# Score products of one tile issued as one group, with the order on the other engines changed around them

### Which function is being tuned?

```python
h = rms_norm(x, norm_w)
rq, rk, rv, rg, sq, sk, sv, sg = split(h @ w_in)          # 256 256 512 512 512 128 128 512 columns
# A: retention, 4 heads, chunks of 128, in recurrent form
ro = retention(rotary(rq), rotary(rk), rv)                # (scores * decay) @ v  +  q @ state
ro = group_norm(ro) * ret_norm_w * silu(rg)
# B: sliding-window attention, 8 query heads, 2 key heads of width 64, window 128
q, k = rms_norm(sq, q_norm_w), rms_norm(sk, k_norm_w)
logits = q @ k_band.T / 8 + bias                          # band = previous block and current block
probs = softmax(concat([logits, sink]))[..., :-1]
so = (probs @ v_band) * silu(sg)
out = x + concat([ro, so]) @ w_out
```

### What does the change do?

The two pairs of attention score products and retention's score products of a tile, which contract over 64 rows, are issued one after the other; before, a projection of 128 rows stood between each two. Body before: q k, scores of the current block, v, scores of the previous block, retention gate, retention scores, q of the attention, state. Body after: q k, v, all three kinds of scores, q of the attention, retention gate, state. Retention's scores move to the banks of the two gates, so the gates' projections wait for the mask on VectorE, and retention's scores for the gates' activations of the tile before. On ScalarE the copy of v comes ahead of the exponentials of the current block, and a one-column exponential after the gates has its table loaded there in each of the first 12 tiles. On VectorE both denominators are added and then inverted in one reciprocal, ahead of the second half of the residual. On GpSimd the gate of the attention is divided ahead of retention's mixing. The four last bodies keep their order on TensorE.

```diff
@@ -198,7 +198,7 @@
 
 
         B_QK, B_V, B_SQ, B_SKV, B_RG, B_SG = bank[0], bank[1], bank[0], bank[1], bank[2], bank[3]
-        B_SC, B_SP, B_PS = [bank[6], bank[4]], [bank[5], bank[7]], [bank[6], bank[4]]
+        B_SC, B_SP, B_PS = [bank[6], bank[4]], [bank[5], bank[7]], [bank[2], bank[3]]
         B_KV, B_PR, B_O, B_PV = bank[5], bank[4], [bank[7], bank[6]], [bank[5], bank[7]]
 
         L_SC, L_PS, L_SP, L_PR = [bank[0], bank[1]], [bank[0], bank[1]], [bank[6], bank[4]], bank[7]
@@ -512,18 +512,18 @@
                 project(f, b_skv(f), C_SKV, 256, p_skv)
 
             def proj_rg(t):
-                if t == 0:
-                    pe.wait_ge(v_xT, 2 * LEAD + 2)
-                if 0 < t <= TAIL:
+                if t < TAIL:
+                    pe.wait_ge(v_sT, 2 * t + 1)
+                if t == TAIL:
                     pe.wait_ge(a_gr, t)
                 if t > TAIL:
                     pe.wait_ge(v_ot, 2 * t - 3)
                 project(t, B_RG, C_RG, 512, p_rg)
 
             def proj_sg(t):
-                if t == 0:
-                    pe.wait_ge(a_vb, 3)
-                if 0 < t <= TAIL:
+                if t < TAIL:
+                    pe.wait_ge(v_sT, 2 * t + 2)
+                if t == TAIL:
                     pe.wait_ge(a_gs, t)
                 if t > TAIL:
                     pe.wait_ge(v_ot, 2 * t - 2)
@@ -582,7 +582,14 @@
 
             def ret_scores(t):
                 wait_qkT(pe, t)
-                pe.wait_ge(a_p, n_scores(t) + 2)
+                if t == 0:
+                    pe.wait_ge(v_xT, 2 * LEAD + 2)
+                    pe.wait_ge(a_vb, 3)
+                if 0 < t < TAIL:
+                    pe.wait_ge(a_gr, t)
+                    pe.wait_ge(a_gs, t)
+                if t >= TAIL:
+                    pe.wait_ge(a_p, n_scores(t) + 2)
                 for h in range(4):
                     lo = (h % 2) * 64
                     ins = pe.matmul(b_ps(t)[h % 2][:, (h // 2) * 128:(h // 2 + 1) * 128],
@@ -656,10 +665,8 @@
             def out_part(t, hf, chunks):
 
                 first, last_one = chunks in (ALL, UPPER), chunks in (ALL, LOWER)
-                if first and hf == 0 and t + 1 < TAIL:
+                if first and t + 1 < TAIL:
                     pe.wait_ge(a_p, n_scores(t + 2))
-                if first and hf == 1 and t + 1 < TAIL:
-                    pe.wait_ge(v_sT, 2 * t + 4)
                 if first and hf == 0 and TAIL <= t + 1 < NT:
                     pe.wait_ge(a_gr, t + 2)
                 if first and hf == 1 and TAIL <= t + 1 < NT:
@@ -722,13 +729,13 @@
             for t in range(TAIL):
                 f = t + LEAD
                 proj_qk(f)
+                proj_v(f)
                 scores_cur(t)
-                proj_v(f)
                 if t > 0:
                     scores_prev(t)
-                proj_rg(t)
                 ret_scores(t)
                 proj_sq(f)
+                proj_rg(t)
                 ret_state(t)
                 ret_out(t)
                 proj_skv(f)
@@ -936,9 +943,9 @@
                 cast(n)
             for t in range(NT):
                 f = t + LEAD
-                exps(t, 0)
                 if f < NT:
                     copy_v(f)
+                exps(t, 0)
                 if t > 0:
                     exps(t, 1)
                 if t > 0 and f + 2 < NT:
@@ -963,7 +970,8 @@
                 if t < TAIL:
                     gate_ret(t)
                     gate_swa(t)
-                if t == TAIL - 1:
+                if t < TAIL:
+
                     act.activation(warm[:, :], eps5[:, :], AF.Exp)
             for half in range(2):
                 act.wait_ge(p_tm, half + 1)
@@ -1067,18 +1075,18 @@
                                             ALU.subtract, ALU.mult)
                 ins.then_inc(v_y, 1)
 
-            def denominators(t, g):
-                dve.wait_ge(p_pv, 2 * t + g + 1)
+            def denominators(t):
                 if t == 0:
                     dve.wait_ge(a_es, 1)
-                out = b_pv(t)[g][:, 0:260].rearrange("p (h e) -> p h e", h=4)
                 if t > 1:
                     dve.wait_ge(g_gs, 2 * t - 2)
-                dve.tensor_tensor(den[t % 2][:, g * 4:(g + 1) * 4], out[:, :, 64], esink[:, g * 4:(g + 1) * 4],
-                                  ALU.add).then_inc(v_den, 1)
-                dve.wait_ge(v_den, 2 * t + g + 1)
-                dve.reciprocal(den[t % 2][:, 8 + g * 4:8 + (g + 1) * 4],
-                               den[t % 2][:, g * 4:(g + 1) * 4]).then_inc(v_rec, 1)
+                for g in range(2):
+                    dve.wait_ge(p_pv, 2 * t + g + 1)
+                    out = b_pv(t)[g][:, 0:260].rearrange("p (h e) -> p h e", h=4)
+                    dve.tensor_tensor(den[t % 2][:, g * 4:(g + 1) * 4], out[:, :, 64], esink[:, g * 4:(g + 1) * 4],
+                                      ALU.add).then_inc(v_den, 1)
+                dve.wait_ge(v_den, 2 * t + 2)
+                dve.reciprocal(den[t % 2][:, 8:16], den[t % 2][:, 0:8]).then_inc(v_rec, 1)
 
             def mix_swa(t, g):
                 dve.wait_ge(g_gs, 2 * t + g + 1)
@@ -1195,9 +1203,9 @@
                 if 0 < t < TAIL:
                     residual(t - 1, 0)
                     scale_qk(f)
+                denominators(t)
+                if 0 < t < TAIL:
                     residual(t - 1, 1)
-                denominators(t, 0)
-                denominators(t, 1)
                 if t >= TAIL:
                     residual(t - 1, 0)
                 if t + 1 == NT:
@@ -1256,7 +1264,7 @@
                 pool.tensor_tensor(mixed[:, 0:512], ybuf, gate_r, ALU.mult).then_inc(g_mr, 1)
 
             def gate_den(t, g):
-                pool.wait_ge(v_rec, 2 * t + g + 1)
+                pool.wait_ge(v_rec, t + 1)
                 pool.wait_ge(a_gs, t + 1)
                 if t > 0:
                     pool.wait_ge(v_ms, 2 * t)
@@ -1303,11 +1311,9 @@
                 if t < 2:
                     for n in pieces_of(1, 512 * t):
                         cast(n)
-                if 0 < t < TAIL:
-                    mix_ret(t)
                 gate_den(t, 0)
                 gate_den(t, 1)
-                if t == 0:
+                if t < TAIL:
                     mix_ret(t)
             mix_ret(NT - 1)
 
```

### Where does the old version spend its time?

How to read it: one execution, slowest core, us unless ns; L and a number is a source line. 1 busy time by engine, 2 the same in 40 slices (tenths; PEclk the granted TensorE clock), 3 DMA queues, 4 the chain that set the end, 5 groups by cost and what they waited for, 6 DMA issues and landing times.

```text
span 299.9 us, 7066 instructions; the slowest of 8 cores (296.1 to 299.9 us)
## 1 busy us (share of the span) xinstructions
PE 265.4 (88%) x1734; PEld 130.2 (43%) x1734; DVE 177.0 (59%) x543; ACT 198.0 (66%) x385; POOL 173.3 (58%) x194
## 2 busy tenths in 40 slices
PE   0766979787798999999999999999999997998975
PEld 0623445434253545454545454545454543344431
DVE  0544555526597575758484847584848485575651
ACT  1936348985857767676767676868566689487730
POOL 2126664434893939393938484857574747767830
PEclk9997989999999999999999999999999999899997
DMA  6999999999999776776797865797461525234521
GB/s 166 280 334 311 301 319 327 242 168 278 293 139 250 200 166 205 142 224 129 200 159 175 182 173 171 159 199 157 124 162 57 161 55 160 59 123 120 150 86 70
DMA packets 62983, 55.30 MB, mean 184 GB/s; under 512 B 44288, under 2 KB 46432, under 8 KB 62944
## 3 DMA queue, kind: packets, MB, share of 16 engines
q1 hardware_dynamic: 61888, 53.80, 68.7%
q0 software_dynamic: 1056, 1.05, 2.3%
HBM read 37.14 MB, written 8.39 MB: 152 GB/s over the span
## 4 chain that ended last, share of the span: by engine, by line
PE 65%; DMA 8%; ACT 7%; issue 7%; DVE 6%; POOL 3%; SPq 1%; POOLq 0%; ACTq 0%; DVEq 0%
PE p_b L471 38%; PE p_b L683 16%; DMA s_xs<-x 5%; DMA s_st<-w_in 3%; POOL s_Pbf L1247 3%; PE p_b L551 3%; PE p_b L483 2%; ACT s_w_in_bf L767 1%; PE p_b L636 1%; ACT s_Pff L866 1%; DVE s_w_out_bf L980 1%; PE p_b L639 1%; PE p_b L588 1%; DVE s_ys L1065 1%; PE p_b L602 1%
## 5 line engine op out<-in xcount | busy, mean ns | idle before, releaser
L471 PE MATMUL p_b<-s_w_in_bf,s_xT 128*128 128x512 bf16 (+1 forms) x688 | 150.2, 365 | 6.6 <-DVE s_xT L985 3.1
L471 PEld LDWEIGHTS p_b<-s_w_in_bf,s_xT 128*128 128x128 bf16 x688 | 63.5, 99 | 68.4 <-issue 15.3
L683 PE MATMUL p_b<-s_w_out_bf,s_mT 128*128 128x512 bf16 x256 | 61.4, 395 | 0.2 <-DMA s_mT<-s_mixed 0.2
L1247 POOL TENSOR_TENSOR s_Pbf<-s_Pff,s_EBc 128x512 bf16<-128x512 f32 x32 | 39.9, 1269 | 24.7 <-ACT s_Pff L866 24.6
L1256 POOL TENSOR_TENSOR s_mixed<-s_ys,s_gates 128x512 bf16<-128x512 f32 x16 | 20.3, 1267 | 44.5 <-ACT s_gates L846 40.3
L866 ACT ACTIVATE s_Pff<-p_b,s_mtmp 128x512 f32<-128x512 f32 x54 | 35.4, 686 | 11.6 <-POOL s_Pbf L1247 11.4
L683 PEld LDWEIGHTS p_b<-s_w_out_bf,s_mT 128*128 128x128 bf16 x256 | 25.3, 101 | 33.0 <-issue 6.6
L1032 DVE TENSOR_TENSOR s_sT<-p_b,s_par 128x256 bf16<-128x256 f32 x32 | 12.1, 419 | 31.9 <-PE p_b L588 31.9
L1095 DVE TENSOR_TENSOR s_xr<-p_b,s_xr 128x512 f32<-128x512 f32 x32 | 22.0, 689 | 14.0 <-PE p_b L683 13.4
L1247 POOL TENSOR_TENSOR s_Pbf<-s_Pff,s_EBp 128x512 bf16<-128x512 f32 x22 | 27.8, 1284 | 0.0
L866 ACT ACT_TABLE_LOAD x11 | 14.1, 1283 | 20.1 <-PE p_b L551 20.0
(11 more groups left out here) (107 smaller groups left out, 376.4 us busy)
## 6 DMA issues: line engine op xcount, KB each, us to landing
s_xs<-x SPq DMA_DIRECT2D x16, 512.0 KB, 5.6
s_xr<-x SPq DMA_DIRECT2D x16, 512.0 KB, 5.8
out<-s_xr SPq DMA_DIRECT2D x32, 256.0 KB, 2.5
s_st<-w_in SPq DMA_DIRECT2D x9, 512.0 KB, 14.0
s_rt<-rope SPq DMA_DIRECT2D x16, 256.0 KB, 6.4
s_xr<-w_in SPq DMA_DIRECT2D x6, 512.0 KB, 15.4
s_w_out_bf<-w_in SPq DMA_DIRECT2D x4, 512.0 KB, 12.2
s_st<-w_out SPq DMA_DIRECT2D x4, 512.0 KB, 10.0
```

Source lines behind the costliest of these rows:

```text
L471: ins = pe.matmul(out[:, 0:n], xT[t % NXT][:, c, :], w_in_bf[:, c, c0:c0 + n], start=c == 0, stop=c == 7)
L683: ins = pe.matmul(b_out(t)[hf][:, :], mT[t % 2][:, c, :], w_out_bf[:, c, hf * 512:(hf + 1) * 512], start=first and c == chunks[0], stop=la ...
L1247: pool.tensor_tensor(Pbf[2 * g + which][:, :], p_buffer(t, which, g), EB[:, g * 4:(g + 1) * 4, :].rearrange("p h i -> p (h i)"), ALU.mult) ...
```

### How long did it take before?

| | us |
|---|---|
| median of 3 runs | 302.16 |
| the profiled execution, its own time | 301.48 |
| its span, slowest core (3) | 299.9 |
| spans of the 8 cores | 296.1 to 299.9 |
| TensorE busy | 265.4 (88%) |
| ScalarE busy | 198.0 (66%) |
| VectorE busy | 177.0 (59%) |
| GpSimd busy | 173.3 (58%) |

### What happened to the run time?

About level: a run takes 0.44% less time than it did.

The changed kernel takes 301.13 us (median), the kernel before 302.50 us in the same comparison: a ratio of 0.9956, 95% interval 0.9936 to 0.9976. It is faster by 0.4%; 296.7 us had been forecast, with a range of 293.5 to 300. Each median is of eight executions, one of which ran in the chip's slower state (about 334 us); the ratio leaves these two out. The profiled execution took 300.53 us.

The account below looks back on a forecast made before the run. TensorE, running without gaps mid-span, was taken to bound the kernel. From 302.2 us, 4.1 for grouped score products and 1.4 at the start were subtracted, giving 296.7 us, range 293.5 to 300.

Parts of the forecast that it names:

- The saving on TensorE: Steady bodies on TensorE: each separate group of 64-row products costs about 0.18 us, so grouping three saves 0.36 us a body.
- The assumed 0.22 us for a pair of score products: On TensorE, pairs using different row halves run side by side at 1.74 / 8 = 0.22 us each; leaving costs about 0.10.
- that every body would keep this saving, 4.1 us in all: Grouping on TensorE saves 0.36 us in each of 11 tiles and 0.18 in the first, 4.1 us in all.
- the rotation that the query product meets one block earlier: Counter-case: this and ScalarE's chain become the limit; every tile waits 0.7 us where 0.36 was saved, giving about 305 us.
- the scaling of the queries with 0.58 us in hand: End of ScalarE's chain, 0.58 us before the next body's first product; the shorter body takes 0.36, the later chain the rest.
- The tail keeps its order.: Last bodies of the span: order unchanged, so no gain or loss entered the sum.
- At the start 1.4 us.: Start: retention scores no longer wait for the first exponentials, 1.1 us, and retention's mask comes earlier; 1.4 us together.
- the other parts would not pay by themselves: Mid-span, table load, single reciprocal and GpSimd's new order should not pay alone, as exponentials, divisions and masks hide behind TensorE.

### Why was the prediction wrong?

A body is TensorE's work for one tile; body 1 is the first full one, bodies 2 to 11 are the steady ones, and the tail bodies are the last four.

**The saving on TensorE was sized rightly.** The forecast took 0.18 us for each separate group of products over 64 rows, 0.36 us for a body. An undisturbed body fell from 15.29 to 14.89 us, 0.40. The assumed 0.22 us for a pair of score products inside a group is what the changed kernel shows: two pairs start to start in 0.44 us, where the lone pair took 0.32 before.

**The step that failed: that every body would keep this saving, 4.1 us in all.** The forecast added nothing for the waits that a shorter body meets, and that is the main cause of the small outcome: TensorE did 5 us less work, but waits took the saving back, in the steady bodies, in body 1 and in the first tail body. The mean span over the cores fell by 1.3 us instead of 5.5. Of what is missing, 1.9 us lie in bodies 2 to 11, 1.8 in body 1, 0.9 in the first tail body and 1.0 ahead of body 1; the end of the span was 1.3 us shorter, with less time at the lower clock, which no forecast had named.

**In the steady bodies it was the rotation.** The forecast had named the rotation that the query product meets one block earlier, and had then left it out of the sum; the chain that it weighed instead, the scaling of the queries with 0.58 us in hand, held nothing up there. In every second body the query product waits 0.32 us for VectorE's rotation, so that bodies take 14.89 and 15.24 us in turn, and bodies 2 to 11 gave 1.7 us in the mean over the cores instead of 3.6. VectorE is late there since it stops for 0.42 us after every 128 of its instructions; a body now has 64 of them, so the stop falls into every second body, always between the gate's division and the rotation, where nothing is to spare. With 53 idle waits put at the head of VectorE's program, which moves the stop to a place where VectorE waits anyway, all these waits vanished and bodies 2 to 11 took 148.8 us on the best core, against 150.6 us on the best core of the changed kernel and 152.8 before the change. The forecast could not have read this stop off its rows; it could have charged the rotation. What is left of the difference in the mean are mostly waits for the transposes of mixed, 0.2 to 1.0 us on four cores (0.3 to 2.4 us on six with the stop moved), which the kernel before did not have in the middle.

**"The tail keeps its order."** TensorE's does, GpSimd's does not. Retention's mix of body 11 now stands behind the division of the gate, which waits for the attention product, and the weighting of the first tail scores stands behind it: the first tail body takes 9.05 us instead of 8.16. With the mix of that one body put back it took 8.16 again. The other suspect, a residual that VectorE now adds later, was not it: with the residual put back the score product's wait fell from 1.06 to 0.2 us and the body grew to 9.5.

**"At the start 1.4 us."** The wait of 1.1 us for the first exponentials did go, and 0.6 us were gained ahead of body 1, but body 1 took 1.5 us more. Most of this comes with the grouping: with TensorE's old order put back in the changed kernel body 1 took 20.0 us instead of 21.4, and with the grouping put alone into the kernel before 20.8 instead of 19.9. Gathering the scores also gathers their waits: two of 0.8 and 1.2 us became one of 2.3 to 3.2, the query product then waits another 0.6 to 0.8 us for the rotation, and on 7 of 8 cores TensorE's clock fell from 2.4 to 1.2 GHz for 3.4 or 6.8 us, which no core did there before. The Trainium skill, page "TensorE: Matmul & The Clock Gate", section "HAM oscillation — how this bites in real kernels", says that waits between products can bring the clock down; the trace agrees in that. How the 1.5 us divide stays open: with the scores of body 1 taken apart four cores kept their clock, but the body stayed at 21.4 us, and these four were only 0.1 us shorter than the others, since the product with w_out then waited up to 2.5 us for transposes. Why these came later in that run is not settled.

**That the other parts would not pay by themselves was right, but they were not idle.** With everything but TensorE's order changed the kernel took 1.004 times the time before, with TensorE's order changed alone 1.014 times, since the rotation then came up to 0.7 us late in most bodies. Together they gave 0.996: the other parts make room for the grouping. Which of them does is read from the trace and was not run alone: with the denominators earlier and inverted at once, the rotation starts 2.70 to 3.05 us after the body's start, without 3.52.

**That a run came out at the forecast is partly luck.** With the stop moved and the one mix put back the kernel took 296.65 us, 0.982 of the time before, close to the 296.7 forecast. The two edits account for 1.9 us of the 3.5 by which the mean span fell; body 1 was still 1.1 us longer than before the change, the transposes were still waited for, and 1.6 us of the fall, 1.0 of them ahead of body 1, are not explained by the edits.

### What carries over to other kernels?

When an engine without a gap gets less to do, take each wait that it now meets earlier and compare its releaser's end with the new time of need, to a tenth of a microsecond; here a stop of 0.42 us in VectorE's stream was enough to use the margin up. An order changed for the steady body also changes the first and the last one: follow each engine's queue across the border to the tail. And gathering work that waits gathers the waits, so look at the granted clock behind them.

### What did the runs show of the hardware?

VectorE's instruction stream stops for 0.42 us at every 128th instruction, waits counted, even between two waits that are both satisfied (the usual step there is 0.07 us). The stop is hidden where the engine waits anyway: with its place moved by 53 instructions put ahead, it fell into a wait of 3.32 us, and ten bodies went from 150.6 to 148.8 us on the best core. For TensorE, entering a group of products over 64 rows behind one of 128 rows costs about 0.08 us (1.82 against 1.74 us for eight products ahead of it) and leaving it about 0.1 us (0.32 against 0.22 us for a pair); two such groups saved in a body were worth 0.40 us.
